# A sum of gathered rows in front of the mixing's part of its round, on TensorE

## The chip, the cores and the metric

The kernel runs on one core of a Trainium2 chip. The time is that of one execution on the device, in microseconds; the median of three runs is given. The profile is of one further execution, with its own time.

The engines are named as in the profile: PE (TensorE, matmuls; PEld is its weight load), DVE (VectorE), ACT (ScalarE), POOL (GpSimd, which issues the gathers here) and SP (which issues the loads of weights). Each runs its own instructions in the order in which they are written, and they meet at semaphores. L748 is line 748 of the kernel before.

## The reference

One decoder layer on 1024 tokens of 1024 floats. A mixer (windowed attention and chunked retention, merged by gates, one output projection, LayerNorm) is followed by a retrieval of single-neuron experts, which has most of the memory traffic:

```
h = x @ w_in                       # q, k, v of attention and retention, gates
attn = sliding_window_attention(...); ret = retention_chunkwise(...)
merged = sigmoid(gate_a) * (attn @ w_attn) + sigmoid(gate_b) * (ret @ w_ret)
x = layer_norm(ALPHA * x + merged @ w_out)

q = (x @ w_query).reshape(T, 8, 2, 128)            # 8 heads, 2 halves
half_scores = einsum("thpd,pnd->thpn", q, sub_keys)
half_vals, half_idx = top_k(half_scores, 16)       # of 128, each half
top_scores, top_pos = top_k(all 256 sums of pairs of half_vals, 16)
experts = the pair's index in 16384; gates = softmax(top_scores)
act = gelu(einsum("phkd,pd->phk", expert_down[experts], x))
y = einsum("phk,phkd->pd", gates * act, expert_up[experts])
x = layer_norm(ALPHA * x + y)
```

Each token draws 8 x 16 = 128 experts, and each expert's two rows (down and up, 4 KB each) are gathered from DRAM.

## The kernel before

The 1024 tokens are four **blocks** of 256, in two tiles of 128 partitions. Per block and tile 128 experts are gathered for each token. A gather brings one expert for each of 128 tokens, down and up row together: 8 KB a partition, 1 MB. Two gathers are a **group**; a block has 128 groups (64 for each tile), numbered g, and the work on them goes in **rounds** of the same number. 1024 gathers make up most of the traffic.

A group goes through four engines:

- POOL gathers its two row sets (L385) into a ring of 12 buffers, six pairs. It first waits (`up_done`) until PE has summed the group that had the buffers before, in general six groups earlier.
- DVE's `dots` (L1179): two products of the down rows with the tokens, one for each row set, each reduced to a column `hdot`.
- ACT's `weigh`: gelu (L491), times the gate (L494), and a diagonal of 32 columns from it (L501, `diag`).
- PE's `up` (L748): four matmuls that multiply the up rows with the diagonals and add into `acc`, **the group's sum**. It then frees the buffers for POOL.

Beside a block's groups runs **the mixing of the next block**: the projections (L574, L579), attention, retention, branches (L671), output (L684), the norm, then the retrieval's query products (L579 again, `query`) and half scores (`halves`, L715), and DVE's top 16 and picks from them. These 82 **parts** are dealt over the rounds of the block by a table of efforts (`spread`): in every round each engine does its share of the parts that fall due. PE may be up to three parts ahead only at the very start of the list. In the first block the rest of the block's own mixing is also dealt out this way up to round 30 (`follow`), and the next block's mixing starts at round 36 in place of 9. The last block has no mixing beside it.

The order within a round g, before: on PE the parts that are due, then (at some rounds) the final norm's `scale` and `shift` (L723), then the sum of group g-1. On ACT `weigh(g)`, then its share of the parts: the copies out of PSUM, among them L399 (a query out of PSUM) and L472 (half scores). On DVE `dots(g)`, then its share of the parts that PE had in round g-1. Its top 16 of the half scores begins with the MAX8 of L806, straight from the bank that PE filled, once ACT's copy of the other tile's scores (L472) out of the same bank is done.

In the loop's blocks (second and third) the retrieval's parts lie so: query 0 in round 91, halves 0 in 92, and so on up to query 5 with halves 4 in round 107, query 6 with halves 5 in 110, query 7 in 113, halves 6 in 114, halves 7 in 115; then picks and the exponentials, until gates in the last rounds. Four PSUM banks are used in turn by the parts; `acc` has banks of its own.

The lines around the change are printed here; `body` is the loop over the rounds on PE.

Of the kernel before, what the change touches and what calls it, by code (L numbers as in the profile page):

```python
# [87 lines left out]
FOLLOW_END = 30  # L88
# [4 lines left out]
MIX_START = 9  # L93
FIRST_MIX_START = FOLLOW_END + 6
# [56 lines left out]
def build(nc, xT_d, xn_d, w_d, keys_d, const_d, par_d, rows_d, out_d):  # L151
    slopes = [float(2.0 ** (-8.0 * (h + 1) / AH)) for h in range(AH)]
    chunk_decay = [float(np.exp(np.float32(P) * g)) for g in log_gammas()]
    with ExitStack() as ctx:
# [111 lines left out]
        def at(b, per, n):  # L266

            return b * per + n

        def started(b):  # L270

            return not isinstance(b, int) or b > 0
# [21 lines left out]
        def buffer(g, i):  # L294
            return PLACE[g] * PAIR + i
# [5 lines left out]
        def quadrant(n):  # L301

            return slice(n * Q, (n + 1) * Q)
# [15 lines left out]
        def follow(g, mix, done):  # L319

            goal = sum(effort <= FOLLOW_EFFORT[-1] * (g + 1) / (FOLLOW_END + 1) for effort in FOLLOW_EFFORT)
            while done[0] < goal:
                next(mix)
                done[0] += 1

        def spread(g, mix, done, ahead=False, begin=MIX_START):

            share = EFFORT[-1] * (g - begin + 1) / (MIX_END - begin)
            goal = sum(effort <= share for effort in EFFORT)
            if ahead:  # L330
                goal = max(goal, min(AHEAD, (g - begin) // 2 + AHEAD + 1))
            while done[0] < goal:
                next(mix)
                done[0] += 1
# [210 lines left out]
        def _(pe):  # L545
# [175 lines left out]
            def over_all(out, row):  # L721

                return pe.matmul(out, ident[:, row:row + 1].to_broadcast([P, P]), norms[:, :], start=True, stop=True, skip_group_check=True)  # L723

            def scale(b, t):

                pe.wait_ge(acc_read, at(b, TILES, t + 1))
                for k in range(KD):
                    last = over_all(acc[:, t, k * P:k * P + P], FINAL_NORM + k)
                last.then_inc(final_spread, 1)  # L730

            def shift(b, t):

                pe.wait_ge(final_scaled, at(b, TILES, t + 1))
                for k in range(KD):
                    last = over_all(acc[:, t, k * P:k * P + P], FINAL_NORM + KD + k)
                last.then_inc(final_spread, 1)

            def up(b, g):

                t, s0 = g // TGROUPS, (g % TGROUPS) * PAIR
                if g % TGROUPS == 0 and started(b):
                    pe.wait_ge(out_ready, at(b, TILES, t - 1))
                pe.wait_ge(diag_ready, at(b, GROUPS, g + 1))
                for n in range(2):
                    for i in range(PAIR):

                        last = pe.matmul(acc[quadrant((s0 + i) % NQ), t, n * 512:n * 512 + 512], diag[:, g % 2, i, :],  # L748
                                         rows[:, buffer(g, i), 1, n * 512:n * 512 + 512],
                                         start=s0 + i < NQ, stop=s0 + i >= SLOTS - NQ, skip_group_check=True)  # L750
                last.then_inc(up_done, 1)
# [11 lines left out]
            def body(b, mix, own=None, own_done=None):  # L763
                done = [0]
                for g in range(HEAD, GROUPS):
                    if own and g <= FOLLOW_END:
                        follow(g, own, own_done)
                    if mix:
                        spread(g, mix, done, ahead=g > FOLLOW_END or not own, begin=FIRST_MIX_START if own else MIX_START)
                    if g == HEAD and started(b):  # L770
                        shift(b - 1, 1)
                    elif g == TGROUPS + 8:
                        scale(b, 0)
                    elif g == TGROUPS + 12:
                        shift(b, 0)
                    up(b, g - 1)

            own, own_done = mixer(0, FIRST), [0]
            for _ in LEAD:
                next(own)  # L780
            head(0, own, own_done)
            body(0, mixer(1), own, own_done)
            head(1)
            with pe.Fori(1, BLOCKS - 1) as b:
                body(b, mixer(b + 1))
                head(b + 1)
            body(BLOCKS - 1, None)
            up(BLOCKS - 1, GROUPS - 1)
            scale(BLOCKS - 1, 1)
# [518 lines left out]
```

## Time and profile before

| | |
|---|---|
| median of 3 runs | 3227.01 us (3226.87 to 3232.88) |
| the profiled execution | 3229.0 us |
| its span in the trace | 3227.2 us |
| busy: PE, DVE, POOL, ACT | 2345.2, 2185.3, 1158.1, 813.8 us |
| moved by DMA | 1236.78 MB, mean 383 GB/s |
| chain that ended last | DMA 33%, PE 29%, DVE 21%, issue 10% |

No engine is busy all the time. The page cuts the span into 40 slices, from which the stages are seen: the first 300 us load weights and do the first block's mixing, then the gathers run to the end. A look at the whole is not enough here, as PE, DVE and DMA bound different stretches; the views used below go from the page to windows, and from windows to the rows of a timeline. In a timeline an entry such as [20.59 <-PE ps L748] behind a row is the time that the engine idled before it and what ended it; a row without one idled less than the view notes, and in the page's groups and the timeline "x8" counts records. The chain of waits lists the pieces of work that followed each other up to the end, with the start and length of each.

### The profile page before, as it was taken

Reading aid. Unit: us, or ns where it says so; the run is one execution under the profiler, and the core shown is the slowest. Engines: PE = TensorE matmul, PEld = TensorE weight load, DVE = VectorE, ACT = ScalarE, POOL = GpSimd, SP = SyncE. Lnnn points to the kernel's source line nnn. Section 1 sums busy time; section 2 is a strip of 40 time slices with the busy share of each in tenths; the row PEclk is TensorE's granted clock in tenths of the full one; section 3 lists DMA queues with packets and bytes.
Section 4 is the critical chain, followed back from the end, with each engine's and each line's share of the span. In section 5 each row is a group of like instructions: output and inputs, shape, how many; then the busy total and the mean of one; then the engine's idle time right before and its main releaser. Section 6 shows DMA issues by size and latency. Waiting matters only on the chain.

```text
span 3227.2 us, 36587 instructions
## 1 busy us (share of the span) xinstructions
PE 2345.2 (73%) x11008; PEld 1293.8 (40%) x11008; DVE 2185.3 (68%) x5295; ACT 813.8 (25%) x2961; POOL 1158.1 (36%) x1028
## 2 busy tenths in 40 slices
PE   8896757889886767788776578688778544555555
PEld 7784324456653334445543235355544110001001
DVE  1317788885478878855568777856568988665444
ACT  1101322432222233322222224322122222222221
POOL 0002333333332443433333433434333443545452
PEclk9998878989987888899988789899989777777777
DMA  4245999999999999999999999999999999999996
GB/s 151 87 168 203 421 419 405 375 375 417 421 404 421 402 421 408 419 421 421 421 412 421 405 396 408 406 421 421 421 408 418 395 421 422 410 415 421 422 421 285
DMA packets 170605, 1236.78 MB, mean 383 GB/s; under 512 B 18944, under 2 KB 19104, under 8 KB 20384
## 3 DMA queue, kind: packets, MB, share of 16 engines
q0 software_dynamic: 147456, 1073.81, 80.6%
q1 hardware_dynamic: 21792, 156.36, 12.1%
q10 hardware_dynamic: 1152, 4.19, 0.3%
q8 instruction: 90, 1.47, 0.2%
q14 instruction: 115, 0.94, 0.1%
HBM read 1230.09 MB, written 4.19 MB: 382 GB/s over the span
## 4 chain that ended last, share of the span: by engine, by line
DMA 33%; PE 29%; DVE 21%; issue 10%; ACT 3%; POOL 2%; DVEq 0%; POOLq 0%; ACTq 0%; SPq 0%
DMA rows<-rows_dram,expert 33%; PE ps L579 11%; PE ps L748 9%; DVE rows L1179 7%; PE ps L684 3%; PE ps L574 3%; POOL rows L385 2%; PE ps L671 2%; DVE laid L1120 1%; DVE rest L810 1%; DVE onehot L1024 1%; DVE onehot L1029 1%; DVE part_e L1031 1%; ACT diag L501 1%; DVE expert L1112 1%
## 5 line engine op out<-in xcount | busy, mean ns | idle before, releaser
L385 POOL DMA_INDIRECT rows<-rows_dram,expert x1024 | 1157.9, 1131 | 2026.7 <-PE ps L748 1447.4
L1179 DVE CUSTOM_DVE_ANT_0 rows<-rows,laid 128x1024 f32<-128x1024 f32 x1024 | 1223.6, 1223 | 634.3 <-DMA rows<-rows_dram,expert 600.4
L748 PE MATMUL ps<-rows,diag 128*32 128x512 f32 x4096 | 1097.3, 737 | 701.5 <-ACT diag L501 701.2
L748 PEld LDWEIGHTS ps<-rows,diag 128*32 128x32 f32 x4096 | 207.1, 125 | 1446.6 <-ACT diag L501 993.4
L579 PE MATMUL ps<-xT,weights 128*128 128x256 f32 x2880 | 664.2, 390 | 36.8 <-DVE ret L929 23.1
L579 PEld LDWEIGHTS ps<-xT,weights 128*128 128x128 f32 x2880 | 555.3, 195 | 189.2 <-issue 86.8
L491 ACT ACTIVATE hact<-hdot 128x2 f32<-128x2 f32 x512 | 103.8, 203 | 1884.0 <-DVE hdot L1179 1883.1
L501 ACT ACTIVATE diag<-const,hact 128x32 f32<-128x32 f32 x1024 | 272.7, 313 | 100.4 <-PE ps L748 85.1
L494 ACT ACTIVATE hact<-hact,gate 128x1 f32<-128x1 f32 x1024 | 245.6, 286 | 16.8
L574 PEld LDWEIGHTS ps<-weights,xT 128*128 128x128 f32 x1152 | 132.0, 194 | 13.9 <-issue 13.7
L684 PE MATMUL ps<-weights,merged 128*128 128x128 f32 x1024 | 123.2, 284 | 16.9 <-DVE merged L953 16.9
L574 PE MATMUL ps<-weights,xT 128*128 128x128 f32 x1152 | 134.7, 278 | 0.0
L684 PEld LDWEIGHTS ps<-weights,merged 128*128 128x128 f32 x1024 | 120.8, 199 | 27.5 <-issue 12.6
L1120 DVE COPY laid<-x 32x1024 f32<-32x1024 f32 x128 | 87.7, 685 | 2.3
L1179 DVE DVE_READ_ACCUMULATOR2_ANT hdot<- 128x1 f32 x1024 | 83.9, 82 | 0.0
L950 DVE SCALAR_TENSOR_TENSOR pick8k<-pick8k,ps 128x512 f32<-128x512 f32 x32 | 21.9, 685 | 76.1 <-PE ps L671 76.1
L723 PE MATMUL ps<-norms,const 128*128 128x128 f32 x384 | 53.0, 297 | 20.2 <-DVE x1n L962 10.9
L446 ACT ACTIVATE pick8k<-ps 128x512 f32<-128x512 f32 x40 | 23.6, 590 | 172.1 <-PE ps L579 133.9
L592 PE MATMUL ps<-kT,merged 64*128 64x256 f32 x128 | 39.8, 456 | 35.5 <-issue 15.0
L671 PE MATMUL ps<-attnT,weights 128*128 128x256 f32 x256 | 64.2, 395 | 0.9 <-ACT pick8k L456 0.9
L723 PEld LDWEIGHTS ps<-norms,const 128*128 128x128 f32 x384 | 49.7, 207 | 31.9 <-DVE x1n L962 11.3
L671 PE MATMUL ps<-pick8k,weights 128*128 128x256 f32 x256 | 60.5, 379 | 0.0
(151 smaller groups left out, 1502.0 us busy)
## 6 DMA issues: line engine op xcount, KB each, us to landing
weights<-weights_dram SPq DMA_DIRECT2D x140, 1024.0 KB, 9.1
rows<-rows_dram,expert POOLq DMA_INDIRECT x1024, 19.7
xT<-xT_dram SPq DMA_DIRECT2D x4, 1024.0 KB, 9.0
x1n<-xn_dram SPq DMA_DIRECT2D x4, 1024.0 KB, 13.6
out_dram<-x ACTq DMA_DIRECT2D x8, 512.0 KB, 8.8
const<-const_dram SPq DMA_DIRECT2D x1, 730.0 KB, 8.2
par<-par_dram SPq DMA_DIRECT2D x1, 260.0 KB, 10.3
keys<-keys_dram SPq DMA_DIRECT2D x1, 128.0 KB, 9.7
```

The costliest lines, as they stand in the source:

```text
L385: pool.indirect_dma_start(out=rows[:, buf].rearrange("p a d -> p (a d)"), out_offset=None, in_=rows_d, in_offset=bass.IndirectOffsetOnAxis ...
L491: act.activation(hact[:, g % DEPTH, :], hdot[:, g % DEPTH, :], ACT.Gelu).then_inc(gelu_done, 1)
L494: ins = act.activation(hact[:, g % DEPTH, i:i + 1], hact[:, g % DEPTH, i:i + 1], ACT.Copy, scale=gate[:, t, s0 + i:s0 + i + 1])
L501: ins = act.activation(diag[:, g % 2, i, :], fold, ACT.Copy, scale=hact[:, g % DEPTH, i:i + 1])
L574: last = pe.matmul(o, xT[:, k, t * P:t * P + P], w[:, u, k, :], start=k == 0, stop=k == KD - 1)
L579: last = pe.matmul(bank[:, u * NT:u * NT + NT], w[:, u, k, :], xT[:, k, :], start=k == 0, stop=k == KD - 1)
L671: last = pe.matmul(bank[:, side * NT:side * NT + NT], w[:, m % 2, side * 4 + k, :], src[:, k, :], start=k == 0, stop=k == 3)
L684: last = pe.matmul(o, merged[:, k, t * P:t * P + P], w[:, u, k, :], start=k == 0, stop=k == KD - 1)
L723: return pe.matmul(out, ident[:, row:row + 1].to_broadcast([P, P]), norms[:, :], start=True, stop=True, skip_group_check=True)
L748: last = pe.matmul(acc[quadrant((s0 + i) % NQ), t, n * 512:n * 512 + 512], diag[:, g % 2, i, :], rows[:, buffer(g, i), 1, n * 512:n * 512 ...
L1120: ins = dve.tensor_copy(laid[quadrant(s), c, :], x1[quadrant(c), t, :])
L1179: ins = dve.tensor_tensor_reduce(rows[:, buf, 0, :], rows[:, buf, 0, :], laid[:, first + i, :], 1.0, 0.0, ALU.mult, ALU.add, hdot[:, g % D ...
```

## The change

In PE's loop over the rounds the call of `up(b, g - 1)` and the final norm's spreads now stand ahead of `follow` and `spread`. PE runs the sum of group g-1 first, and the parts of round g after it. The other engines' code is as it was. Both versions have the same instructions.

```diff
             def body(b, mix, own=None, own_done=None):
                 done = [0]
                 for g in range(HEAD, GROUPS):
-                    if own and g <= FOLLOW_END:
-                        follow(g, own, own_done)
-                    if mix:
-                        spread(g, mix, done, ahead=g > FOLLOW_END or not own, begin=FIRST_MIX_START if own else MIX_START)
                     if g == HEAD and started(b):
                         shift(b - 1, 1)
                     elif g == TGROUPS + 8:
                         scale(b, 0)
                     elif g == TGROUPS + 12:
                         shift(b, 0)
+
                     up(b, g - 1)
+                    if own and g <= FOLLOW_END:
+                        follow(g, own, own_done)
+                    if mix:
+                        spread(g, mix, done, ahead=g > FOLLOW_END or not own, begin=FIRST_MIX_START if own else MIX_START)
```

PE at the start of a loop block, round 5, before: a key and value projection (L579 x8 and L574 x16), a query projection of the attention (L579 x16), the final norm's spread (L723), then the sum of group 4 (L748). The rows of L552 to L565 and L744 are registers and waits.

```order
L555 ISA
L565 ISA
L579 MATMUL ps<-xT,weights 128x256 x8
L574 MATMUL ps<-weights,xT 128x128 x16
L552 ISA
L565 ISA
L579 MATMUL ps<-xT,weights 128x256 x16
L734 ISA
L723 MATMUL ps<-norms,const 128x128 x8
L744 ISA
L748 MATMUL ps<-rows,diag 32x512 x4
```

The same place after:

```order
L723 MATMUL ps<-norms,const 128x128 x8
L744 ISA
L748 MATMUL ps<-rows,diag 32x512 x4
L552 ISA
L555 ISA
L565 ISA
L579 MATMUL ps<-xT,weights 128x256 x8
L574 MATMUL ps<-weights,xT 128x128 x16
L552 ISA
L565 ISA
L579 MATMUL ps<-xT,weights 128x256 x16
```

The spread and the sum have moved ahead of the two projections, 40 matmuls.

PE in the loop from round 113 to round 115, before, where query 7 (L579), halves 6 and halves 7 (L715) each have a round of their own; the sums (L748) are those of groups 112, 113 and 114.

```order
L552 REGISTER_ALU
L579 MATMUL ps<-xT,weights 128x256 x16
L744 REGISTER_ALU
L748 MATMUL ps<-rows,diag 32x512 x4
L710 REGISTER_ALU
L715 MATMUL ps<-keys,attnT 128x128 x4
L744 REGISTER_ALU
L748 MATMUL ps<-rows,diag 32x512 x4
L710 REGISTER_ALU
L715 MATMUL ps<-keys,attnT 128x128 x4
```

The same rounds after:

```order
L744 REGISTER_ALU
L748 MATMUL ps<-rows,diag 32x512 x4
L552 REGISTER_ALU
L579 MATMUL ps<-xT,weights 128x256 x16
L744 REGISTER_ALU
L748 MATMUL ps<-rows,diag 32x512 x4
L710 REGISTER_ALU
L715 MATMUL ps<-keys,attnT 128x128 x4
L744 REGISTER_ALU
L748 MATMUL ps<-rows,diag 32x512 x4
L710 REGISTER_ALU
L715 MATMUL ps<-keys,attnT 128x128 x4
```

Each part stands behind the sum of its own round, where it stood ahead of it. Rounds 107 and 110 change in the same way: there query and halves are one part of the row, L579 x16 and L715 x4, and the sum that followed them (group 106, group 109) now runs ahead of them.

## Rows read from the trace of the kernel before

**Rows 1.** The page's slices, 40 of 80.7 us each: GB/s moved

```profile
GB/s 151 87 168 203 421 419 405 375 375 417 421 404 421 402 421 408 419 421 421 421 412 421 405 396 408 406 421 421 421 408 418 395 421 422 410 415 421 422 421 285
```

**Rows 2.** The page's costliest groups: busy, mean ns | idle before, what ended most

```profile
L385 POOL DMA_INDIRECT rows<-rows_dram,expert x1024 | 1157.9, 1131 | 2026.7 <-PE ps L748 1447.4
L1179 DVE CUSTOM_DVE_ANT_0 rows<-rows,laid 128x1024 f32<-128x1024 f32 x1024 | 1223.6, 1223 | 634.3 <-DMA rows<-rows_dram,expert 600.4
```

**Rows 3.** The page's DMA issues: count, median us from issue to landing

```profile
rows<-rows_dram,expert POOLq DMA_INDIRECT x1024, 19.7
```

**Rows 4.** Windows, by block: us, busy of PE, PEld, DVE, ACT, POOL, PEclk, DMA share, GB/s

```profile
310.00:1200.00 890.00, 675.90 (x3280) 391.12 (x3279) 686.05 (x1792) 246.18 (x872) 321.80 (x296) 0.87 0.99 407
1200.00:1830.00 630.00, 477.31 (x2360) 272.69 (x2360) 448.51 (x1060) 171.06 (x620) 240.33 (x214) 0.89 1.01 417
1830.00:2540.00 710.00, 549.93 (x2700) 319.66 (x2702) 511.35 (x1243) 195.94 (x710) 279.24 (x244) 0.87 0.99 409
```

**Rows 5.** Windows of 10 us with dips, second and third block

```profile
1280.00:1290.00 10.00, 6.66 (x26) 1.30 (x22) 8.41 (x34) 1.80 (x6) 3.81 (x5) 0.82 0.87 332
1860.00:1870.00 10.00, 10.00 (x62) 7.75 (x61) 7.32 (x13) 2.43 (x10) 2.33 (x2) 1.00 0.72 268
1870.00:1880.00 10.00, 7.46 (x42) 3.72 (x40) 7.82 (x30) 1.21 (x5) 5.50 (x6) 1.00 0.96 374
1990.00:2000.00 10.00, 10.00 (x72) 6.46 (x70) 9.79 (x22) 4.99 (x18) 5.04 (x5) 1.00 0.87 329
2030.00:2040.00 10.00, 5.44 (x26) 1.11 (x22) 8.42 (x35) 1.81 (x6) 4.72 (x6) 0.84 0.79 302
2390.00:2400.00 10.00, 7.39 (x37) 4.50 (x32) 7.23 (x28) 1.22 (x5) 6.51 (x6) 1.00 0.89 359
2520.00:2530.00 10.00, 4.93 (x12) 0.92 (x14) 9.59 (x19) 3.75 (x12) 2.96 (x2) 0.50 0.81 311
2530.00:2540.00 10.00, 6.29 (x26) 1.20 (x24) 9.58 (x34) 5.09 (x17) 5.52 (x5) 0.84 0.84 324
```

**Rows 6.** Timeline, third block's start, PE and POOL: start, us, engine, work [idle before]

```profile
1864.64 1.94 PE L748 MATMUL ps<-rows,diag 128*32 128x512 f32 x16
...
1867.37 1.86 POOL L385 DMA_INDIRECT rows<-rows_dram,expert  x1 [20.59 <-PE ps L748]
```

**Rows 7.** Timeline, third block, rounds 107 to 110, PE

```profile
2461.40 6.49 PE L748 MATMUL ps<-rows,diag 128*32 128x512 f32 x24 [2.72 <-ACT diag L501]
2467.82 7.17 PE L579 MATMUL ps<-xT,weights 128*128 128x256 f32 x32
2474.83 1.05 PE L715 MATMUL ps<-keys,attnT 128*128 128x128 f32 x8
2475.82 1.91 PE L748 MATMUL ps<-rows,diag 128*32 128x512 f32 x8
```

**Rows 8.** Timeline, the same stretch, ACT

```profile
2464.03 0.37 ACT L472 ACTIVATE merged<-ps 128x256 f32<-128x256 f32 x1
```

**Rows 9.** Timeline, DVE's reads of the halves, second and third block

```profile
1714.93 0.30 DVE L806 MAX8 val<-ps 128x8 f32<-128x128 f32 x1
...
2464.55 0.30 DVE L806 MAX8 val<-ps 128x8 f32<-128x128 f32 x1
...
2478.86 0.30 DVE L806 MAX8 val<-ps 128x8 f32<-128x128 f32 x1
```

**Rows 10.** Chain of waits, third block's end: start, us, what

```profile
2453.45 1.24 DVE onehot L1024
...
2526.19 1.14 DVE rows L1179
...
2532.91 3.10 PE ps L748 x16
...
2540.20 14.72 DMA rows<-rows_dram,expert
```

**Rows 11.** Chain of waits, second block's end

```profile
1790.56 22.29 DMA rows<-rows_dram,expert
```

## What I expect

> **What bounds the kernel now.** I read the page's slices first: between the start (weights and the first block's mixing, no gathers) and the last slice the core moves 402 to 422 GB/s in most slices and never more [rows 1]. 421 GB/s is the ceiling of this kernel, and what can be won or lost is time below it. The costliest groups then say how a gather is held back: POOL's gather (L385) idles 2026.7 us, 1447.4 of it until a sum (L748) has let its buffers go; DVE's dots (L1179) idle 634.3 us, nearly all for rows that have not landed [rows 2]. That is a ring: gather, dots, weights, sum, gather. It has slack, since a gather lands 19.7 us after its issue (median) with up to six groups of two in flight [rows 3]; a sum that is a few us late costs nothing while other gathers are queued, and costs its lateness when they are not.
>
> Third, the bandwidth by stretch, one for each block but the last [rows 4]. Against 421 GB/s the first block (310 to 1200) lacks (421-407)/421 x 890 = 29.6 us, the second (1200 to 1830) 6.0, the third (1830 to 2540) 20.2. The last block has no mixing part to reorder. So the change plays for these 56 us of lost bandwidth, and against new ones.
>
> Fourth, windows of 10 us show where it is lost [rows 5]. In the second and third blocks there are six clear dips with a sum standing behind a mixing part: 332, 268, 374, 329, 302 and 359 GB/s, which lack 2.1 + 3.6 + 1.1 + 2.2 + 2.8 + 1.5 = 13.3 us. Two more, 311 and 324 at the third block's end, lack 4.9; there DVE is busy 9.6 of 10 us: that is DVE's work, not a late sum.
>
> **The change, part by part.** Nothing is added or removed. In each round PE now runs the sum of the round before ahead of the mixing's part. ACT, DVE, POOL and SP keep their order. Every term is a wait that goes or comes. Matmuls keep their length: a sum takes 1.91 us, query and halves 2475.82 - 2467.82 = 8.0 us [rows 7].
>
> *Gain: sums that stood behind a part.* The clearest place is the third block's start. Three groups of matmuls run ahead of the first sum, which starts at 1864.64, and POOL's next gather starts at 1867.37 after 20.59 us of waiting [rows 6]. With the sum first, only the final norm's spread (L723) stays ahead of it. The dip there is 268 GB/s. What can be won in these two blocks is at most 13.3 us, and nothing at the least where the part then shifts the next sum instead. I take 9, about two thirds: in each dip several sums follow each other, and only the first moves the whole way. In steady stretches at 420 GB/s an earlier sum wins nothing, as the gather behind it only queues longer.
>
> *Loss: parts that now stand behind a sum, where DVE waits for the part.* In rounds 107 and 110 (the loop's two blocks) the part is a query product and halves of the retrieval, and DVE takes the top 16 of the halves one round later, after that round's dots. In the third block DVE reads (L806) at 2464.55 and 2478.86, without idle time noted in either row [rows 9], while ACT's copy (L472), which comes after the part, ends at 2464.40 [rows 8]: DVE has nothing to spare. Now the part of round 107 runs after its sum, which starts at 2461.40 because its diagonal was not ready sooner. Three sums take 6.49, so the first takes 6.49 - 2 x 1.91 = 2.67 [rows 7]; the part then starts at 2464.07 and ends at 2472.1, and with the copy of 0.37 DVE can read at about 2472.5. DVE waits **8.0 us**. ACT stands too: it copies the part in its own order, and the next group's weights are queued behind it.
>
> In round 110 the sum that begins at 2475.82 now precedes the part, everything 8.0 late: 2483.8 + 1.9 + 8.0 + 0.4 = 2494.1, where DVE wants it at 2478.86 + 8.0 = 2486.9: another **7.2 us**. Halves that stand alone in the rounds beside them come one sum (1.91) later; I put 1.5 us on them, for a total of about 17.
>
> Is that on the path? The long pieces of the chain of waits from 2453.45 to 2526.19 are DVE's; then come ACT, a sum at 2532.91, and a gather on which all waits from 2540.20 for 14.72 us [rows 10]; the dips of 311 and 324 fall just there. But the gather that ends its chain was in the queue for 22.29 us, from 1790.56 [rows 11], against 14.72: there is work left that hides part of a wait. Between 0 and 17 I take **+9**, the middle.
>
> *First block.* It holds both: 29.6 us below the ceiling, of which a part falls to late sums, and its own retrieval parts late in the block, where DVE consumes them one round on. Its middle is bound by PE's own work, which the order doesn't shorten. I bound it at -12 and +12 and take **0**, as no row decides.
>
> The sum: 0 - 9 + 9 + 17 = **+17 us**. On the profiled execution's own 3229.0 us that is 3246; on the median of the runs, 3227.0, it is **3244**.
>
> **Rivals.** *Faster: the late sum decides.* If the dips are filled whole (13), the first block wins its 12, and the waits at the blocks' ends fall on rows that landed long before, then only one wait of 8 in the third block is left: -13 - 12 + 8 = -17, **3210**. For it speaks that POOL's largest wait is the sum [rows 2] and 20.59 us at one place [rows 6]. Against it speaks that DVE reads the halves with no idle time at all [rows 9], where its chain is what ends [rows 10]. It decides if DMA still has some 10 us of gathers queued when DVE stops in round 108. The Trainium skill, "Perfetto Trace Analysis", section "Optimization Strategy", speaks for this rival: find the gaps on the engine that matters and make what it waits for start sooner, which for DMA is the sum. By that rule alone the time would be 13 + 12 = 25 us less, about 3202; the trace agrees that gathers wait on sums (1447.4 us), and speaks against it at 2464.55, where DVE ends a chain too.
>
> *No change: the two cancel.* The second block's end hides its waits wholly (0) and the first block gains 8: -8 - 9 + 17 = 0, **3227**. For it: in the second block the chain waits 22.29 us on one gather [rows 11]. Against: it needs both at once.
>
> *Much slower.* The first block's retrieval pays too (+8), and the second block's end pays in full: 8 - 9 + 17 + 17 = +33, **3260**.
>
> **How the numbers follow.** A difference under 0.2% (6.5 us) can't be told from no change here. My forecast, +7 to +26, has a chance of 0.47; much slower 0.15; no change 0.15; faster 0.23. That makes slower 0.62, same 0.15, faster 0.23. The likeliest case's own range is 3234 to 3253. The range for 8 in 10 reaches up into the much slower case (3262, leaving 0.08) and down to a gain of 14 (3213, leaving 0.12): 3213 to 3262.
>
> **What would show it right or wrong.** In the profile after: right, if DVE's first read of the halves (L806) shows idle time of some 8 us behind ACT's copy or PE (L715) in rounds 108 and 111 of the middle blocks, and the DMA dips at 2520 to 2540 grow from 4.9 us to some 20. Right on the gain, if POOL's wait of 20.59 us at the third block's start is shorter by 10 or more and the 268 GB/s window is filled. Wrong, if DVE's waits are there and the bandwidth in the windows behind them stays at 420 (queued gathers covered them), or if the dips only move by a round. The second block's end is the open one: a dip between 1780 and 1830 that is deeper than before would say that it pays.

## The result and the profile after

The changed kernel takes **3283.1 us** (median of 4 runs, 3280.9 to 3285.0) where the kernel before takes 3227.0: a ratio of 1.0171, 95% interval 1.0159 to 1.0183. It is slower by 56 us. I had forecast slower, 3244, and 3262 at most.

The page after, its bandwidth by slices, the costliest groups beside [rows 1 to 3], and two that had no place there:

```profile
GB/s 154 91 154 226 421 370 372 367 367 420 421 421 388 376 421 410 406 421 421 421 413 342 414 421 411 389 421 421 421 413 382 328 422 421 421 421 419 422 421 300
...
L385 POOL DMA_INDIRECT rows<-rows_dram,expert x1024 | 1129.1, 1103 | 2114.0 <-PE ps L748 1552.7
L748 PE MATMUL ps<-rows,diag 128*32 128x512 f32 x4096 | 1159.1, 741 | 827.5 <-ACT diag L501 826.0
L1180 DVE CUSTOM_DVE_ANT_0 rows<-rows,laid 128x1024 f32<-128x1024 f32 x1024 | 1217.8, 1223 | 536.6 <-DMA rows<-rows_dram,expert 503.6
...
L807 DVE MAX8 val<-ps 128x8 f32<-128x128 f32 x64 | 18.5, 289 | 109.4 <-ACT merged L472 81.1
...
rows<-rows_dram,expert POOLq DMA_INDIRECT x1024, 18.0
```

The sums are ahead now, and yet POOL waits longer for them: 1552.7 us where it was 1447.4 [rows 2]. Gathers land sooner after their issue (18.0 against 19.7), which fits fewer of them being queued. DVE waits less for rows and, as the new entry, 109.4 us ahead of MAX8 (L807 here, L806 before), the first read of half scores. The slices show new holes at 370, 342 and 328 GB/s.

The windows by block, with the cuts moved by the delay (against [rows 4]):

```profile
310.00:1225.00 915.00, 686.59 (x3233) 385.95 (x3233) 680.75 (x1787) 245.90 (x872) 317.36 (x295) 0.86 0.97 395
1225.00:1870.00 645.00, 499.07 (x2408) 279.79 (x2407) 451.94 (x1065) 172.81 (x625) 235.02 (x216) 0.88 0.99 406
1870.00:2600.00 730.00, 561.33 (x2700) 317.39 (x2702) 509.96 (x1241) 195.88 (x707) 264.40 (x244) 0.88 0.98 401
```

Against 421 GB/s these lack 56.5, 23.0 and 34.7 us, where 29.6, 6.0 and 20.2 were lacking: 27, 17 and 14 us more. The place is seen in how much later the same group's first dots start than before. In the first block the delay is 1.5 us at group 8 and 19.8 at group 32, and 25.7 at the end. In the second it is 26.0 at group 108 and 48.7 at group 120, and back to 38.9 when the third block starts. In the third it is 35.5 at group 108, 59.9 at group 120, and 57 in the last block. **Three jumps of 18 to 24 us make most of the loss**, and each is a stretch of the retrieval's half scores. A smaller one stands at the first block's end, where the second block's retrieval runs: 20.2 at group 98, 25.5 at group 118.

The third jump in rows. The timeline of PE, ACT and DVE at the third block's end (answering to [rows 7 to 9]):

```profile
2496.92 3.63 PE L748 MATMUL ps<-rows,diag 128*32 128x512 f32 x8 [12.72 <-ACT diag L501]
2500.48 8.17 PE L579 MATMUL ps<-xT,weights 128*128 128x256 f32 x32
2508.49 1.05 PE L715 MATMUL ps<-keys,attnT 128*128 128x128 f32 x8
...
2508.69 0.60 ACT L399 ACTIVATE attnT<-ps 128x512 f32<-128x512 f32 x1 [9.52 <-PE ps L579]
2509.58 0.38 ACT L472 ACTIVATE merged<-ps 128x256 f32<-128x256 f32 x1 [0.29 <-PE ps L715]
...
2510.11 0.30 DVE L807 MAX8 val<-ps 128x8 f32<-128x128 f32 x1 [9.98 <-ACT merged L472]
...
2534.24 0.30 DVE L807 MAX8 val<-ps 128x8 f32<-128x128 f32 x1 [9.74 <-ACT merged L472]
...
2560.37 0.30 DVE L807 MAX8 val<-ps 128x8 f32<-128x128 f32 x1 [4.48 <-ACT merged L472]
```

Before, the same query product and half scores (round 107) ran while PE would have waited for that diagonal, and PE idled only 2.72 us behind them [rows 7]:

```profile
2450.33 7.46 PE L579 MATMUL ps<-xT,weights 128*128 128x256 f32 x32
2457.63 1.05 PE L715 MATMUL ps<-keys,attnT 128*128 128x128 f32 x8
```

Read the rows of after from the top. PE idles 12.72 us for a diagonal, runs the sum at the lower of its two clock levels (granted clock 0.50, that is 1.2 GHz: 3.63 us; the 1.91 us of [rows 7] were at 1.00), then the query product, then the half scores. ACT stands 9.52 us at the copy of the query, and copies the half scores as soon as they are done. DVE, which before had no idle time at these reads, waits 9.98, 9.74 and 4.48 us: 24.2 in all, and the delay there grew by 24.4.

In the chain of waits the same stretch, which was DVE's before [rows 10], has become a circle through all three engines (ACT's short pieces and most of DVE's are left out):

```profile
2496.92 3.63 PE ps L748 x8
2500.55 8.10 PE ps L579 x32
2508.65 0.91 PE ps L715 x8
...
2518.77 1.14 DVE rows L1180
2521.28 3.63 PE ps L748 x8
2524.91 7.87 PE ps L579 x32
2532.78 0.91 PE ps L715 x8
```

DMA runs dry behind it. The windows at that end, where before 311 and 324 were the worst [rows 5]:

```profile
2520.00:2530.00 10.00, 8.71 (x28) 5.03 (x29) 4.50 (x8) 2.38 (x10) 1.88 (x2) 0.68 0.85 331
2530.00:2540.00 10.00, 7.22 (x37) 3.90 (x36) 4.54 (x22) 2.09 (x7) 2.82 (x3) 1.00 0.53 184
2540.00:2550.00 10.00, 4.45 (x10) 1.36 (x11) 8.97 (x17) 1.22 (x5) 0.94 (x2) 0.50 0.88 370
2550.00:2560.00 10.00, 10.00 (x49) 7.13 (x50) 5.88 (x12) 3.09 (x12) 3.42 (x3) 0.98 0.56 210
2560.00:2570.00 10.00, 4.56 (x24) 1.58 (x20) 7.82 (x28) 1.70 (x7) 5.15 (x6) 0.87 0.88 342
2570.00:2580.00 10.00, 3.21 (x8) 0.55 (x8) 8.36 (x32) 1.22 (x5) 1.88 (x2) 0.67 0.95 369
2580.00:2590.00 10.00, 4.76 (x12) 0.93 (x14) 9.59 (x19) 3.85 (x12) 3.21 (x2) 0.67 0.56 205
```

Against 421 GB/s these seven lack 22 us, where the two of before lacked 4.9.

### The profile page after: what moved, and what is told of

It reads as the page before. It is cut to its first block, busy times and chain, and to the rows that moved or that the text cites. A ratio compares the mean times of both kernels' runs of the same rounds, so it can differ in the third digit from the quotient of the medians.

```text
span 3282.4 us, 36587 instructions
## 1 busy us (share of the span) xinstructions
PE 2388.6 (73%) x11008; PEld 1293.9 (39%) x11008; DVE 2182.1 (66%) x5295; ACT 815.0 (25%) x2961; POOL 1129.3 (34%) x1028
## 4 chain that ended last, share of the span: by engine, by line
PE 33%; DMA 27%; DVE 22%; issue 10%; ACT 5%; POOL 2%; DVEq 1%; POOLq 0%; ACTq 0%; SPq 0%
DMA rows<-rows_dram,expert 27%; PE ps L579 12%; PE ps L748 11%; DVE rows L1180 7%; PE ps L574 4%; PE ps L671 2%; POOL rows L385 2%; DVE rest L811 1%; PE ps L684 1%; ACT diag L501 1%; DVE laid L1121 1%; DVE val L814 1%; DMA weights<-weights_dram 1%; ACT hact L494 1%; DVE idx L810 1%
## 5 line engine op out<-in xcount | busy, mean ns | idle before, releaser
L385 POOL DMA_INDIRECT rows<-rows_dram,expert x1024 | 1129.1, 1103 | 2114.0 <-PE ps L748 1552.7
L748 PE MATMUL ps<-rows,diag 128*32 128x512 f32 x4096 | 1159.1, 741 | 827.5 <-ACT diag L501 826.0
L748 PEld LDWEIGHTS ps<-rows,diag 128*32 128x32 f32 x4096 | 217.2, 125 | 1618.4 <-ACT diag L501 1148.1
L579 PE MATMUL ps<-xT,weights 128*128 128x256 f32 x2880 | 659.1, 388 | 21.5 <-DMA weights<-weights_dram 10.6
L579 PEld LDWEIGHTS ps<-xT,weights 128*128 128x128 f32 x2880 | 551.8, 194 | 171.6 <-issue 78.7
L574 PEld LDWEIGHTS ps<-weights,xT 128*128 128x128 f32 x1152 | 133.6, 196 | 13.9 <-issue 13.7
L574 PE MATMUL ps<-weights,xT 128*128 128x128 f32 x1152 | 136.4, 280 | 0.0
L807 DVE MAX8 val<-ps 128x8 f32<-128x128 f32 x64 | 18.5, 289 | 109.4 <-ACT merged L472 81.1
L723 PE MATMUL ps<-norms,const 128*128 128x128 f32 x384 | 54.9, 305 | 16.4 <-DVE x L1156 15.1
L723 PEld LDWEIGHTS ps<-norms,const 128*128 128x128 f32 x384 | 51.6, 215 | 30.5 <-DVE x L1156 18.0
```

What stands on the lines that cost most here:

```text
L385: pool.indirect_dma_start(out=rows[:, buf].rearrange("p a d -> p (a d)"), out_offset=None, in_=rows_d, in_offset=bass.IndirectOffsetOnAxis ...
L574: last = pe.matmul(o, xT[:, k, t * P:t * P + P], w[:, u, k, :], start=k == 0, stop=k == KD - 1)
L579: last = pe.matmul(bank[:, u * NT:u * NT + NT], w[:, u, k, :], xT[:, k, :], start=k == 0, stop=k == KD - 1)
```

## Experiments

Each run is timed against the kernel before on the same chip; there the kernel before took 3230 to 3231 us. A number with a sign is the difference to it; what is "back" is what that leaves of the 56. In the diffs `late` means that the sum goes first and the parts after it, as in the changed kernel; otherwise the order is that of before. The theories go by letters, each told where it first comes. A, which I held at the start, is that DVE waits for half scores that stand behind a sum; B and C put the loss on the dense rounds and on PE's clock.

### Which rounds carry the loss

**The retrieval put back.**

```diff
+late = not (own and (g <= FOLLOW_END or g >= 98) or not own and g >= 91)
```

> The parts go ahead of the sum again in the rounds of the retrieval (the first block's rounds up to 30 and from 98, the loop blocks' from 91); the sum stays ahead in all others. Theory A (DVE waits for half scores that now stand behind a sum): the trace after shows 33.6 us of such waits in the first block's rounds up to 30, 22.4 and 24.2 at the ends of the second and third block, and none of it is left: 3227 less what the earlier sums win, 3217 to 3230. Rival B (sums ahead of the dense projections, branches and the like make every part late): most of the 56 us stays, 3260 or more. Rival C (PE does its sums more often at its lower clock: PE is busy 43 us longer and sums 62 us longer in the trace after): about half of the 56 us stays, 3250.

Measured: 3230.6, ratio 0.9998 (0.9989 to 1.0008). All of the loss is gone, so B and C fall. C falls by the profile too. The sums' busy time, in this run and then in the run with the ends alone (below):

```profile
L748 PE MATMUL ps<-rows,diag 128*32 128x512 f32 x4096 | 1147.0, 741 | 769.2 <-ACT diag L501 767.4
```

```profile
L748 PE MATMUL ps<-rows,diag 128*32 128x512 f32 x4096 | 1101.9, 733 | 749.2 <-ACT diag L501 749.0
```

Here the sums take 50 us more than the 1097.3 of the kernel before and the time is the same; there they take 5 us more and the time is 34.5 us longer. A longer busy time of PE is not what costs. But the expected gain is not there either: sums ahead in 239 of the 369 rounds won nothing.

**The first block's own retrieval alone.**

```diff
+late = own and g <= FOLLOW_END
```

> The kernel before with the sum ahead only in the first block's rounds 5 to 30. Theory A: the groups of the first block were 19.8 us late at group 32 in the trace after, and nothing in it gave that back: 3227 + 20 = 3247 (3241 to 3250). Rivals B and C: these are 26 of 369 rounds, and hold few of the dense parts, so 3227 to 3233.

Measured: 3252.5, ratio 1.0070 (1.0053 to 1.0087), +21. The 26 rounds hold two fifths of the loss.

**The retrieval at the blocks' ends alone.**

```diff
+late = (own and g >= 98) or (not own and g >= 91)
```

> The kernel before with the sum ahead only in the retrieval's rounds at the blocks' ends (from 98 in the first block, from 91 in the loop's). Theory A: what the trace after adds there, 7 us in the first block, 21 less 10 given back in the second, 22 in the third: 3227 + 40 = 3267 (3257 to 3277). Rival B: 3227 to 3233, as the dense rounds are as before. Rival C: in between, 3240.

Measured: 3265.5, ratio 1.0110 (1.0093 to 1.0127), +34.5. The two add up to 56, the whole.

**Rounds 107 and 110 of the two loop blocks alone.** These are the two waits that the prediction priced.

```diff
+late = not own and g in (107, 110)
```

> The kernel before with the sum ahead in rounds 107 and 110 of the two loop blocks alone. Theory A: the two waits that the prediction worked out (8.0 and 7.2) come, measured at 9.0 to 10.0 in the trace after; the third block pays both, the second keeps 8 to 13 of its 18: 3231 + 19 + 10 = 3260 less up to 5: 3255 (3250 to 3262). Rival F (the waits are hidden by gathers in flight and the loss at the ends comes from the other rounds): 3231 to 3238.

Measured: 3253.0, ratio 1.0069 (1.0053 to 1.0084), +23. For these waits the prediction had 15.2 in the third block and 9 in the second, about 24. The dots' delay goes from -1 to 18.4 us in the second block and is back at 8.7 when the third starts; there it goes from 9.2 to 27.1 and ends at 24.2. F falls. The DVE waits at the two ends of this run, second block and third:

```profile
DVE val L813 <- ACT merged L472: 19.5, 2, 9.8
```

```profile
DVE val L813 <- ACT merged L472: 17.8, 2, 9.1
```

### Which part behind the sum it is

**Half scores ahead of the query product in their round.** The sum stays first, the two parts behind it change places (and the first block's list follows suit).

```diff
+for _h in (4, 5):
+    _n = PARTS.index(("halves", _h))
+    PARTS[_n - 1], PARTS[_n] = PARTS[_n], PARTS[_n - 1]
...
-        FIRST += [("exp0", (_p[1] - 3) // 2)]
-    elif _p[0] == "halves" and _p[1] in (4, 6):
+        FIRST += [("exp0", (_p[1] - 3) // 2)] + ([("gates0", 1)] if _p[1] == 5 else [])
+    elif _p[0] == "halves" and _p[1] == 6:
```

The table of efforts was changed with it, so that the rounds stay the same.

> The changed kernel, and half scores 4 and 5 change places with the query product that stood ahead of them in the same round (107 and 110 of the loop's blocks; in the first block's own retrieval too). The sum is still first. Theory A: DVE's wait in rounds 108 and 111 falls from 9 to 10 us each to about 2, as only the sum and 1.05 us of half scores stand ahead of the copy; 3283 - 14 in the third block, less up to 14 in the second and some 5 to 10 in the first: 3250 (3240 to 3263). Rivals B and C: the order of sums and parts and the sums' clock stay, so 3283 (within 6).

Measured: 3244.8, ratio 1.0048 (1.0031 to 1.0065), +14: 42 us of the 56 are back, with every sum where the change put it. ACT's wait at the query's copy is not what was won. Here it is over the whole run, first of the changed kernel, then of this one:

```profile
ACT attnT L399 <- PE ps L579: 167.1, 24, 9.7
```

```profile
ACT attnT L403 <- PE ps L583: 166.3, 26, 10.6
```

ACT stands as long as before the swap, only no longer ahead of these half scores.

**The same swap on the kernel before**, as a control.

> The kernel before (parts ahead of the sum) with half scores 4 and 5 ahead of the query product of their round. Control for the run of the changed kernel with the same swap, which won 38 us. Theory A (that win came from DVE's wait behind a sum): before, DVE reads the halves without waiting, so nothing is to be won: 3231 (within 6). Rival D (the swap is worth time of its own, whatever the sums do): well below, 3215 or less.

Measured: 3231.7, ratio 1.0006 (0.9996 to 1.0015). The swap is worth nothing by itself; what it won came out of the wait.

**Half scores back ahead of the sum, query products left behind it**, first block up to round 30.

```diff
+late = not (own and g in (5, 12, 17, 24, 26))
```

> The changed kernel, with the part ahead of the sum again only in the five rounds of the first block up to 30 that have half scores (5, 12, 17, 24, 26); the query products there stay behind the sums. Theory A, in its narrow form (what counts is that the halves stand behind a sum whose diagonal is made late, as ACT first copies the query): the 20 us of that stretch go, 3283 - 18 = 3265 (3262 to 3270), as compared with before 3231: +34. Rival G (the query behind the sum delays ACT, and with it all diagonals, wherever the halves stand): most of the 20 us stays, 3278 or more.

Measured: 3284.2, ratio 1.0161 (1.0146 to 1.0177), +54: nothing that can be told from noise came back. My theory in its narrow form falls. Its timeline shows why:

```profile
366.62 7.92 PE L579 MATMUL ps<-xT,weights 128*128 128x256 f32 x32
...
376.32 1.16 PE L715 MATMUL ps<-keys,attnT 128*128 128x128 f32 x8
...
374.58 0.60 ACT L399 ACTIVATE attnT<-ps 128x512 f32<-128x512 f32 x1 [9.28 <-PE ps L579]
...
376.37 1.28 ACT L478 ACT_TABLE_LOAD   x1
...
380.39 0.36 ACT L472 ACTIVATE merged<-ps 128x256 f32<-128x256 f32 x1
...
380.91 0.30 DVE L813 MAX8 val<-ps 128x8 f32<-128x128 f32 x1 [8.73 <-ACT merged L472]
```

DVE stops at 372.2. The half scores are ahead of their own sum here, but still behind the query product of two rounds earlier, which now starts behind its sum at 366.62 and ends at 374.5; so they are done only at 377.5. ACT copies them at 380.39: it had stood 9.28 us at the copy of the query, and the weights of two groups and an exponential with its table loads were queued between. Of DVE's 8.73 us, some 5.3 pass before the half scores are done and the rest in ACT's queue. What comes ahead of both is the **query product behind the sum**.

**The reverse: query products back ahead of the sum, half scores left behind it**, first block up to round 30.

```diff
+                    if own and g <= FOLLOW_END:
+                        queries(g, mix, done, own, own_done)
                     up(b, g - 1)
```

`queries` (not shown) issues those of the round's parts that are query products, up to the first that is none.

> The changed kernel, and in the first block's rounds up to 30 only the query products (rounds 10, 16, 22) go ahead of the sum again; the half scores there stay behind it. With the half scores put back in their place nothing was won (3284). Theory A2 (the query product behind the sum is what costs: ACT, which works in order, stands at its copy with the next groups' diagonals and the copy of the half scores queued behind it, and DVE waits for that copy last): the 20 us of that stretch go but for a few, 3283 - 16 = 3267 (3263 to 3272). Theory A (the half scores behind the sum): 3283.

Measured: 3267.3, ratio 1.0109 (1.0094 to 1.0125), +36: 20 us are back, about all that these rounds cost. The dots' delay at group 32 is -2.1, where it was 19.8. The narrow form is out. A2 stands in that the query product is what costs; that it does so by holding ACT does not, as the swap above left ACT standing and won 42 us.

**The same in all blocks.**

```diff
-                    if own and g <= FOLLOW_END:
+                    if mix and (own and g <= FOLLOW_END or g >= 91):
```

> The changed kernel with the query products of the retrieval ahead of the sum in every block (first block up to round 30, all from round 91), every half score behind it. Theory A2: nearly all of the 56 us goes; DVE's waits in rounds 108 and 111 fall from 9 to 10 us to what one sum and 1.05 us of half scores take, 2 to 3 us, and those of the last half scores (rounds 114, 115) stay at 4.2 and 4.5: 3231 + 4 to 20 = 3243 (3233 to 3253). Theory A (the half scores behind the sum): 3270 or more.

Measured: 3242.1, ratio 1.0031 (1.0022 to 1.0040), +11: 45 of the 56 us are back, by moving the query products alone, and no half score. DVE's waits over the whole run, first of the changed kernel, then of this one:

```profile
DVE val L807 <- ACT merged L472: 81.1, 11, 12.4
...
DVE val L807 <- ACT vr L472: 27.9, 9, 8.3
```

```profile
DVE val L822 <- ACT merged L472: 16.5, 10, 3.0
...
DVE val L822 <- ACT vr L472: 11.8, 5, 4.9
```

109 us became 28. The kernel before has 9.8 there; the 11 us that this run is slower than it are within the 18 that are left.

So one thing explains all five runs: what costs is that DVE's half scores come behind a query product that itself stands behind a sum. It is enough to put the product ahead of the sum, or the half scores ahead of the product; to put the half scores ahead of their own sum alone is not, as far as the first block shows.

### Where the expected gain went

**Sums ahead only in dense rounds that DVE doesn't soon read.**

```diff
+late = (own and 62 <= g < 98) or (not own and (g <= 15 or 46 <= g < 91))
```

> The sum ahead only where DVE doesn't soon read what the part makes: rounds 62 to 97 of the first block, 5 to 15 and 46 to 90 of the loop's. Theory A: in the run with the retrieval put back the dots came 7.5 us sooner over rounds 64 to 108 of the first block, 8 over rounds 44 to 72 of the second and 5 to 8 over those of the third, after 5 to 10 us lost ahead of them on scores and gates that DVE waits for; without these losses the gains stay: about 15, 3216 against 3231 (3211 to 3222). Rival E (those gains were only the lost time caught up again by DMA, as nothing was lost no gain follows): 3231 within 4.

Measured: 3226.4, ratio 0.9987 (0.9978 to 0.9996): 4 us, not 15. E is nearer. The dip at the third block's start was mostly filled, and another came later. Windows of this run; before, the first two were 268 and 374 [rows 5]:

```profile
1860.00:1870.00 10.00, 9.10 (x50) 6.51 (x49) 7.62 (x28) 2.43 (x10) 4.00 (x4) 1.00 1.01 380
1870.00:1880.00 10.00, 7.06 (x33) 2.24 (x31) 5.21 (x12) 1.22 (x5) 4.61 (x4) 0.83 1.00 417
...
1920.00:1930.00 10.00, 10.00 (x48) 6.37 (x40) 8.10 (x32) 0.53 (x2) 3.73 (x4) 0.95 0.78 279
```

And the kernel before in the last of these windows:

```profile
1920.00:1930.00 10.00, 10.00 (x42) 5.71 (x42) 8.28 (x31) 1.24 (x6) 2.82 (x3) 0.74 1.02 422
```

There POOL makes a pause of 12 us in either kernel: this run's row, then the one of before.

```profile
1922.13 0.94 POOL L385 DMA_INDIRECT rows<-rows_dram,expert  x1 [11.60 <-PE ps L748]
```

```profile
1926.35 0.94 POOL L385 DMA_INDIRECT rows<-rows_dram,expert  x1 [11.72 <-PE ps L748]
```

I read it so: before, the gathers still queued cover the pause; with the earlier sum they have been moved already, and DMA runs dry in the pause instead. From 1860 to 2400 both kernels move 412 GB/s. The gather after the pause starts 4.2 us earlier here, but so were the dots of this run at the block's start (4.8), ahead of the dip: the filled dip added nothing.

**The first block's dense rounds alone.**

```diff
+late = own and 62 <= g < 98
```

> The kernel before with the sum ahead only in rounds 62 to 97 of the first block. In the run with the dense rounds of all blocks the trace came 4.7 us sooner by the end of the first block and won nothing in the second and third. Theory H (only there, where PE itself is busy without a break, does an earlier sum win time; elsewhere the same gathers are issued at the same time a few rounds later): as that run, 3231 - 4 = 3227. Rival I (that run's gain is spread, or is noise of single executions): 3230 to 3232.

Measured: 3225.1, ratio 0.9985 (0.9976 to 0.9994), 6 us. All the gain there is lies in the first block; the other blocks' gave nothing. It and the run above are the fastest versions of the series, and the only ones ahead of both kernels; between the two nothing can be told.

## Why the prediction was right and wrong

**The bound and the direction: right.** DMA at 421 GB/s is what the time is made of, the lost bandwidth (27 + 17 + 14 = 58 us more) matches the 56 us, and it is lost where DVE stops at the half scores. For the loop's blocks the rows on which I built the loss [rows 8, 9] were the ones that mattered. The size was not right: the miss of 39 us against 3244 is 21 in the first block's first thirty rounds, 9 of gain that did not come, and 8.5 at the blocks' ends (34.5 in the run with these alone, 26 in the sum).

**The first block, 0 with bounds of 12: the step that failed most.** It cost 21 us in its first thirty rounds alone, and about 5 more at its end. I wrote that the block holds "its own retrieval parts late in the block". That is the next block's retrieval; its own runs in rounds 1 to 30, three query products and five sets of half scores among them from round 5 on. There DVE waits 4.82, 9.37, 7.01 and 12.43 us in the trace after, against 3.59 for one read before; with the query products alone put back, 20 of the 21 us are gone. I had asked of the loop blocks whether DVE reads with no idle time ahead, and had not asked it there. Nor did the bound of 12 come from any row: it was a share of the lost bandwidth, which limits what can be won and says nothing of what can be lost.

**The third block's end, +17: right in kind, short in size.** The waits of 8.0, 7.2 and 1.5 came as 9.98, 9.74 and 4.48. I took 2.67 and 1.91 for the sum in front; it takes 3.63, at the lower clock level (granted clock 0.50) after 12.72 and 8.19 us of idle time; and the product with its half scores, which I had kept at 8.0, takes 9.1 the first time. The third was mis-sized: in the last rounds a query product too stands behind its sum, and I had priced only the sum ahead of a lone half score. In the run with rounds 107 and 110 alone the two that I priced at 15.2 come as 17.8.

**The second block's end, +9 between 0 and 17: near, by luck of two errors.** Its waits were larger (22.4 us in all), and more of them was hidden. The delay grew by 22.7 and gave back 9.8, 13 net. The slack that I read from the longer queue there [rows 11] is borne out: about 10 us go back in the run with two rounds, too. That it is this queue which hides them was not tested by itself.

**The gain, -9 for the dips: wrong.** It measured nil in the second and third block. I counted a filled dip as time won. In the changed kernel itself the window at the third block's start (1900 to 1910 there) moves 420 GB/s, and yet the dots are 38.9 us later at group 0 and 37.9 at group 62. At the one place followed in rows the dip moved to the next pause of the gathers. Only in the first block was something to be had, 4 to 6 us, and there I had entered none. PE's own work bounds DMA there for a stretch (busy 60.0 of 60 us from 700 to 760, at 415 GB/s; 421 with the sum ahead), which fits, but was not tested apart. The rule of the Trainium skill that I had set against the trace ("Perfetto Trace Analysis", section "Optimization Strategy": make what a gap waits for start sooner) would have had 3202. The run with the dense rounds disagrees: the sum of group 4, at 1864.64 before, starts at 1845.78, that gap is mostly filled (268 to 380 GB/s), and the time doesn't follow. The next group's sum starts only 3.7 us sooner (1865.52 before, 1861.80), in a run that was 4.8 ahead at the block's start: one sum moves, and the parts now stand ahead of the next.

**What I said of ACT** ("the next group's weights are queued behind it") was a side remark, and is a link in the first block alone, where some 3 of 8.73 us pass in ACT's queue. At the blocks' ends ACT copies the half scores as soon as they are done, and the chain that I had written down there (sum, query product, half scores, copy, DVE) is what the rows show. I had not seen that the long product in that chain, and not the half scores' own place, is what has to move.

**The rivals.** None came. Of the two conditions of "much slower" (3260), the first block's end paid about 5 of its 8, and the second's 13 of its 17; it had no place for the first block's first 30 rounds. The range ended at 3262 and missed by 21 us. That this is the size of the step that I had left at zero is chance: the other two misses, 9 and 8.5, had used up the room above 3244.

What stays open: in the dense rounds DVE also waits more for scores, gates and branches when the sum is first (for branches 103.0 us with the retrieval put back, 76.1 before), and DMA catches that up later. I did not separate these waits part by part.

## What to carry to other kernels

Of two pieces of work on one engine, ask what the one that is moved back used to fill, and what stands behind it. Here the long query product had run in PE's wait for a diagonal. Behind the sum it starts only when that wait (12.72 us) and the sum (3.63) are over, and the half scores that DVE wants stand behind it: on PE at the blocks' ends, and in ACT's queue as well in the first block. It cost DVE 7 to 12 us at each of the costliest of these reads. An engine that reads with no idle time in the trace before is the place where such a move is paid, in full in the third block here (24.2 us of waits, 24.4 of delay), and it must be looked for in every stretch, the start-up too. A dip in bandwidth is not by its size what filling it wins: here the filled dip came back at the next pause of the gathers.

## What the runs showed that I had not expected

The effects add: the first block's retrieval alone costs 21.4 us and the ends alone 34.5, together 55.9, and the whole change 56. And PE's busy time is no measure of the cost: with the retrieval put back the sums take 1147 us where 1097 were before, and the kernel is as fast. The clock is not the reason, as 105 sums that ran by themselves took over 3 us before and 106 in that run. What changed most is how many ran as a pair. By the profile, two sums that are ready together take 1.94 us (16 records in [rows 6]), hardly more than the 1.91 of one [rows 7]. Of such pairs there are 41 before, 25 in that run and 18 in the changed kernel.
